# A hybrid decoder layer on eight cores: causal mask on GpSimd, softmax sums divided one turn later, transposes in ten turns

## The chip, the cores and the metric

The kernel runs on the 8 cores of one Trainium2 chip, in two dies of four. Each core takes one of the 8 sequences and runs the same program; the cores exchange nothing. The time is the device time of the slowest core, in microseconds (us). Each core has TensorE (PE, matrix products), VectorE (DVE), ScalarE (ACT), GpSimd (POOL) and SyncE (SP, which here only issues DMAs), working in parallel, each through its own instructions in order, and waiting for each other by semaphores.

## What is computed

One decoder layer on x (2048 x 1024 a core), with shift, scale and gate vectors from c:

```python
hn = rms_norm(x, g_mix) * (1.0 + sc1) + sh1
proj = hn @ w_in          # MoBA q/k/v (8 heads), FoX q/k/v (8 heads), forget logits
...
# MoBA: QK norm, partial rotary; each query sees its top-3 past blocks of 256 keys and its own, causal
# FoX: QK norm; causal softmax attention with a cumulative log-forget bias
    s = (jnp.einsum('bhqd,bhsd->bhqs', qc, kf) * scale
         + cq[..., :, None] - cum[..., None, :])
    s = jnp.where(k_pos[None, :] <= q_pos[:, None], s, NEG_INF)
    p = jax.nn.softmax(s, axis=-1)
...
x = x + gt1 * (o @ w_out)
hn = rms_norm(x, g_ffn) * (1.0 + sc2) + sh2
u = hn @ w_up             # then causal depthwise conv of width 3
x = x + gt2 * ((jax.nn.silu(a) * val) @ w_down)
```

## The kernel before

There are three stages: a front (norms, modulation, projections into `MQ MK MV FQ FK FV`), the attention over 16 heads one after the other, and the output and channel part (`RING`). The change lies in the attention.

A head's scores are computed with keys on the partitions and queries along the columns. For query chunk `c` (512 queries) and key tile `j` (128 keys) the part (c, j) has the columns from max(512c, 128j) to 512(c+1). `HEAD_BANKS` packs a head's parts into 34 PSUM banks of 512 columns; two banks make one turn, so a head has `SLOTS` = 17 turns and the kernel 272 (`n` = 17 x head + slot). The block-choice of MoBA and the forget bias ride along as extra rows of q and k (`SW` 72, `FW` 70). Where j >= 4c the first 128 columns are on the diagonal; there a second matmul adds `tribias_b` (-30000 above the diagonal) through the identity.

In turn n, TensorE runs: the scores of n (after exponential n-3 has freed the banks); in four turns of a head (slots 3, 5, 8, 13, table `TJ`) eight 128-column transposes each of the next head's q or k, into bank 7; and the PV matmuls of turn n - `LOOK` (LOOK 3), 128 keys by 65 columns each, 64 of v and one of ones whose result is the softmax sum. They gather a chunk in bank 6. ScalarE takes one exponential of 128x1024 a turn, from PSUM into one of `NPT` = 5 buffers `pt` (L925). When the last part of a chunk is in (`chunk_end`: slots 1, 4, 9 and 16), VectorE takes the reciprocal of the sums (L1175) and the product into `oN` (L970) straight from bank 6; TensorE may open the next chunk only then (`o_sb`). Parts of a later chunk that fall in the closing turn are put off by one turn. VectorE also copies the transposes out of bank 7 (`qk_evict`, L1165); TensorE waits for that (`qk_sb`) before the next transposes and before the next head.

SyncE issues, in this order around here: DMA transposes of `oN` into `oT` for each pair of heads; before pair 5 the eight loads of W_out into `stage` (each from the third on after an earlier one is scaled, `wout_sb`); before pair 6 nine loads of x, after all eight are scaled; before pair 7 seven more, after the last head's transposes. GpSimd scales W_out by the gate (L579), then issues the first three loads of w_up (L581), and has nothing else to do in the attention. The lines L598, L970 and L973 belong to helpers (matmul, tensor_tensor, tensor_scalar), so many different operations share them.

Of the kernel before, what the change touches and what calls it, by code (L numbers as in the profile page):

```python
# [29 lines left out]
def build_program():  # L30
# [412 lines left out]
    def pool_program(e):  # L443
# [11 lines left out]
        e.wait_ge(k_pool, 3)  # L455
        select(res1, ALU.is_ge, NEG, 1, -1).then_inc(k_pool, 1)
        e.wait_ge(k_pool, 6)
        e.tensor_copy(out=tribias_b, in_=res1).then_inc(k_pool, 1)
# [137 lines left out]
    def pe_program(e):  # L596
# [14 lines left out]
        def qk_transposes(hg, grp):  # L611

            QS, KS, VS, W, h = head_cfg(hg)
            src = QS if grp // 2 == 0 else KS
            if hg == 8 and grp == 0:

                e.wait_ge(gain_sb, 32)
                e.wait_ge(pads, 14)
                e.wait_ge(cum_sb, 27)
            for s_ in range(8):  # L620
                last = e.transpose(out=pbank_bf(7)[0:W, s_ * 128:(s_ + 1) * 128],  # L621
                                   in_=src[:, (grp % 2) * 8 + s_, h, 0:W], identity=ident_b)
            last.then_inc(qk_ps, 1)
# [740 lines left out]
```

## Time and profile before

| | |
|---|---|
| time, median of 3 runs | 1066.64 us (1065.4 to 1068.71) |
| profiled execution | 1066.96 us |
| its span, slowest core (3) | 1065.4 us |
| spans of the eight cores | 1057.6 to 1065.4 us |
| busy, share of the span | PE 94%, DVE 59%, ACT 53%, POOL 23% |
| attention, core 3 | 266.65 to 529.46 us |

The trace is that of the slowest core; other cores can be asked for by number. The 1.56 us between span and time lie around the first and last instruction. Matmuls are pipelined, so a busy TensorE need not be at its peak, and "busy" is only a first hint; what counts is which wait ends last. "Granted clock" 1.00 is TensorE's upper level of 2.4 GHz, 0.50 is 1.2 GHz.

### The profile page before, as it was taken

The numbers are of one execution on the slowest core, as the hardware profiler recorded it, in microseconds if no ns is written. First come the engines' busy times: TensorE is split into PE (matmuls) and PEld (weight loads), VectorE is DVE, ScalarE is ACT, GpSimd is POOL, SyncE is SP. The second block draws the span as 40 slices with busy tenths as digits, with TensorE's granted clock in tenths as the row PEclk, the third lists the DMA queues.
The fourth block names the chain that finished last, engine by engine and source line by source line (L and its number), as shares of the span: only waits on it lengthen the run. The fifth ranks groups of instructions, "written<-read, shape, count | busy, mean of one in ns | idle before, by whom it ended". The sixth has DMA issues, their size and how long they took to land.

```text
span 1065.4 us, 21827 instructions; the slowest of 8 cores (1057.6 to 1065.4 us)
## 1 busy us (share of the span) xinstructions
PE 1005.6 (94%) x7646; PEld 543.1 (51%) x7646; DVE 630.8 (59%) x969; ACT 566.2 (53%) x762; POOL 245.4 (23%) x288
## 2 busy tenths in 40 slices
PE   0599999999999999999999999999999999999998
PEld 0455555444666666766555544444444444444443
DVE  2467346678343323323156689984897559866985
ACT  3377335344999999999644644420444014511430
POOL 1134545633000000430000024430233103310330
PEclk9899999999899999999699999999999999999999
DMA  9982447411001111494500034320342103220215
GB/s 252 296 245 60 80 81 120 80 21 21 10 14 22 22 18 22 125 219 111 148 2 1 1 80 119 60 41 1 77 102 40 21 1 100 60 40 8 72 79 237
DMA packets 35081, 82.75 MB, mean 78 GB/s; under 512 B 19488, under 2 KB 19488, under 8 KB 32544
## 3 DMA queue, kind: packets, MB, share of 16 engines
q1 hardware_dynamic: 29648, 55.13, 17.0%
q0 software_dynamic: 5328, 26.23, 14.6%
q8 instruction: 65, 1.06, 0.4%
q14 instruction: 40, 0.33, 0.1%
HBM read 94.99 MB, written 8.39 MB: 97 GB/s over the span
## 4 chain that ended last, share of the span: by engine, by line
PE 79%; DVE 8%; issue 6%; DMA 4%; ACT 2%; DVEq 0%; SPq 0%; ACTq 0%
PE psum L598 68%; PE psum L769 7%; DVE arena L1228 5%; DMA arena<-w_ada 4%; DVE arena L970 2%; PE psum L621 2%; PE psum L647 1%; PE psum L813 1%; ACT arena L925 1%; DVE arena L1175 1%; DVE arena L1219 0%; ACT arena L893 0%; DVE arena L1047 0%; PE psum L711 0%; ACT arena L866 0%
## 5 line engine op out<-in xcount | busy, mean ns | idle before, releaser
L598 PE MATMUL psum<-arena 128*128 128x512 bf16 (+10 forms) x4638 | 898.4, 343 | 47.6 <-DVE arena L1019 36.1
L598 PEld LDWEIGHTS psum<-arena 128*128 128x128 bf16 (+4 forms) x4638 | 390.1, 99 | 448.0 <-issue 72.5
L925 ACT ACTIVATE arena<-psum 128x1024 bf16<-128x1024 f32 x272 | 252.7, 1078 | 10.1 <-PE psum L598 9.1
L1228 DVE SCALAR_TENSOR_TENSOR arena<-psum,arena 128x1023 f32<-128x1023 f32 (+1 forms) x176 | 224.7, 1280 | 32.8 <-ACT arena L962 22.7
L970 DVE TENSOR_TENSOR arena<-psum,arena 128x1024 f32<-128x1024 f32 (+7 forms) x254 | 174.2, 701 | 111.0 <-PE psum L598 94.6
L592 POOL TENSOR_TENSOR arena<-arena 128x1024 bf16<-128x1024 f32 x44 | 107.9, 2452 | 452.9 <-ACT arena L928 248.4
L962 ACT ACTIVATE arena<-psum,arena 128x1024 f32<-128x1024 f32 x88 | 105.8, 1202 | 78.5 <-PE psum L598 63.6
L769 PEld LDWEIGHTS psum<-arena 128*128 128x128 bf16 x2176 | 99.5, 99 | 53.0 <-issue 19.2
L769 PE MATMUL psum<-arena 128*128 128x65 bf16 x2176 | 113.5, 196 | 7.7 <-DVE arena L970 6.4
L961 ACT ACTIVATE arena<-psum 128x2 f32<-128x2 f32 x44 | 7.6, 172 | 185.0 <-PE psum L598 179.7
L1175 DVE RECIPROCAL arena<-psum 128x4 f32<-128x4 f32 x64 | 11.7, 183 | 150.5 <-PE psum L769 150.3
L1047 DVE TENSOR_REDUCE arena<-arena 128x8 f32<-128x512 f32 x64 | 43.6, 682 | 28.2 <-ACT arena L893 28.1
L579 POOL TENSOR_TENSOR arena<-arena 128x1024 bf16<-128x1024 f32 x8 | 18.8, 2357 | 175.2 <-PE psum L769 170.5
L1165 DVE COPY arena<-psum 70x1024 bf16<-70x1024 bf16 (+1 forms) x60 | 41.2, 686 | 17.5 <-PE psum L621 16.3
L928 ACT ACTIVATE arena<-arena 128x1024 f32<-128x1024 f32 x44 | 46.2, 1049 | 9.1 <-DVE arena L1228 9.1
L893 ACT ACTIVATE arena<-psum 128x512 f32<-128x512 f32 x64 | 37.5, 586 | 24.3 <-PE psum L598 23.3
L887 ACT ACTIVATE arena<-arena 128x8 f32<-128x8 f32 x64 | 19.1, 298 | 49.4 <-DVE arena L1047 49.4
L621 PEld LDWEIGHTS psum<-arena 128*72 128x72 bf16 (+1 forms) x512 | 35.0, 114 | 11.7 <-issue 0.8
L621 PE MATMUL psum<-arena 128*72 128x128 bf16 (+1 forms) x512 | 39.9, 221 | 0.0
L1228 DVE SCALAR_TENSOR_TENSOR arena<-arena 128x2 f32<-128x2 f32 x88 | 31.4, 357 | 12.8 <-ACT arena L962 7.8
L934 ACT ACTIVATE arena<-arena 128x1024 bf16<-128x1024 f32 x16 | 16.9, 1057 | 37.4 <-DVE arena L970 37.4
L970 DVE TENSOR_TENSOR arena<-arena 128x1024 bf16<-128x1024 f32 (+8 forms) x53 | 35.4, 667 | 2.2
(89 smaller groups left out, 387.4 us busy)
## 6 DMA issues: line engine op xcount, KB each, us to landing
arena<-x SPq DMA_DIRECT2D x32, 512.0 KB, 11.0
arena<-w_up POOLq DMA_DIRECT2D x22, 512.0 KB, 5.6
arena<-w_down SPq DMA_DIRECT2D x22, 512.0 KB, 4.6
arena<-w_ada SPq DMA_DIRECT2D x4, 2048.0 KB, 30.3
arena<-w_ada POOLq DMA_DIRECT2D x8, 1024.0 KB, 8.0
out<-arena SPq DMA_DIRECT2D x15, 512.0 KB, 2.7
arena<-w_in POOLq DMA_DIRECT2D x6, 1024.0 KB, 8.3
arena<-w_out SPq DMA_DIRECT2D x8, 512.0 KB, 3.7
```

Source lines behind the costliest of these rows:

```text
L592: e.tensor_tensor(out=hT[:, m % NHT, half * HW_:(half + 1) * HW_], in0=ca[uc % 2], in1=cv[uc % 2], op=ALU.mult).then_inc(hT_sb, 1)
L598: return e.matmul(out, lhsT=lhsT, rhs=rhs, start=start, stop=stop)
L621: last = e.transpose(out=pbank_bf(7)[0:W, s_ * 128:(s_ + 1) * 128], in_=src[:, (grp % 2) * 8 + s_, h, 0:W], identity=ident_b)
L769: last = e.matmul(pbank(6)[:, col:col + VW], lhsT=pt[m_ % NPT][:, o_ + qi * 128:o_ + (qi + 1) * 128], rhs=VS[:, j, h, :], start=opens and ...
L893: e.activation(out=sq_s[o % 2], in_=pbank((n - 1) % 4), func=AF.Square).then_inc(sq_sb, 1)
L925: e.activation(out=pt[n % NPT], in_=psum[:, ((n + 2) % 3) * 1024:((n + 2) % 3) * 1024 + 1024], func=AF.Exp).then_inc(p_sb, 1)
L928: e.activation(out=ca[uc % 2], in_=ca[uc % 2], func=AF.Silu).then_inc(act_sb, 1)
L962: e.activation(out=cbuf, in_=ring_buf(u), func=AF.Identity, bias=cbv[:, ch:ch + 1], scale=cw[:, 2, ch:ch + 1]).then_inc(c2_sb, 1)
L970: return e.tensor_tensor(out=out, in0=in0, in1=in1, op=op)
L1047: e.tensor_reduce(out=ss8[o % 2], in_=sq_s[o % 2].rearrange("p (h d) -> p h d", h=8), axis=AX.X, op=ALU.add).then_inc(ss8_sb, 1)
L1165: e.tensor_copy(out=dstT[0:W, half * 1024:(half + 1) * 1024], in_=pbank_bf(7)[0:W, 0:1024]).then_inc(qk_sb, 1)
L1228: return e.scalar_tensor_tensor(out=cbuf[:, c_lo:c_hi], in0=src, scalar=cw[:, q_, ch:ch + 1], in1=cbuf[:, c_lo:c_hi], op0=ALU.mult, op1=AL ...
```

## The change

- **Mask.** `tribias_b`, its three set-up instructions and the second matmul of each diagonal part go. GpSimd zeroes the upper triangle in the exponentials instead, in place in `pt`, by `affine_select`: a single block of 128 columns or two at once where both lie in the buffer at a fitting distance (`DIAG`). Ten selects a head: a pair and a single in slots 0 and 16, a pair in 1 and 4, two pairs in 9, a single in 3 and 8. PV of a turn with a mask waits for `msk_sb`. `LOOK` goes from 3 to 4 and `NPT` from 5 to 6.
- **Sums.** At a chunk's end VectorE copies the 4 x 65 columns raw into `o_raw` (`o_sb`, which frees bank 6); reciprocal and product follow one turn later from there (`on_sb`).
- **Transposes.** The 32 of a head are spread over ten turns, `T_TURNS`; eight still share the bank before a copy.
- **W_out** is scaled by VectorE in turns 2, 7, 12 and 16 of heads 11 and 12 (`WOUT_AT`).
- **Loads of w_up:** two at turn 4, the third after the attention.

```diff
-    LOOK = 3
+    LOOK = 4
...
-    TJ = {}
-    for hg in range(15):
-        for grp in range(4):
-            TJ[SLOTS * hg + (3, 5, 8, 13)[grp]] = (hg + 1, grp)
...
+    T_TURNS = [(0, 0, 4), (1, 4, 8), (3, 8, 10), (5, 10, 13), (7, 13, 16), (10, 16, 20),
+               (11, 20, 24), (13, 24, 27), (14, 27, 29), (15, 29, 32)]
+    TJ = {SLOTS * hg + q_: (hg + 1, t0, t1) for hg in range(15) for (q_, t0, t1) in T_TURNS}
...
+    WOUT_AT = {SLOTS * h_ + q_: p_ for p_, (h_, q_) in enumerate(itertools.product((11, 12), (2, 7, 12, 16)))}
...
         # GpSimd
-        for p_ in range(8):
-            e.wait_ge(wout_in[p_ % 2], 16 * (p_ // 2 + 1))
...
-            e.tensor_tensor(out=woutb[:, p_, :], in0=stage[p_ % 2], in1=gtb[:, 0:1024], op=ALU.mult).then_inc(wout_sb, 1)
-        for m in range(3):
-            e.dma_start(out=wupb[m], in_=wup_v[:, m]).then_inc(wup_in[m], 16)
+        for n in range(NSL):
+            if n == 4:
+                for m in range(2):
+                    e.dma_start(out=wupb[m], in_=wup_v[:, m]).then_inc(wup_in[m], 16)
+            if DIAG[n]:
+                e.wait_ge(p_sb, n + 1)
+            for (a_, b_) in DIAG[n]:
+                if b_ is None:
+                    select(pt[n % NPT][:, a_:a_ + 128], ALU.is_ge, 0.0, 1, -1).then_inc(msk_sb, 1)
+                else:
+                    two = pt[n % NPT][:, a_:2 * b_ - a_].rearrange("p (b c) -> p b c", b=2)[:, :, 0:128]
+                    e.affine_select(out=two, in_=two, pattern=[[0, 2], [1, 128]], compare_op=ALU.is_ge, fill=0.0, base=0,
+                                    channel_multiplier=-1).then_inc(msk_sb, 1)
+        e.wait_ge(pv_ps, NSL)
+        e.dma_start(out=wupb[2], in_=wup_v[:, 2]).then_inc(wup_in[2], 16)
...
         # TensorE
-                                  True, not diag)
-                        if diag:
-                            last = mm(bank[:, o_:o_ + 128], ident_b, tribias_b, False, True)
+                                  True, True)
...
                 e.wait_ge(p_sb, m + 1)
+                if DIAG[m]:
+                    e.wait_ge(msk_sb, MASKED[m])
...
         # VectorE
-                e.reciprocal(out=rden[k % 2], in_=ob[:, :, 64]).then_inc(den_sb, 1)
...
-                tt(oN[p_ % 2][:, 4 * c:4 * c + 4, (hg % 2) * 64:(hg % 2) * 64 + 64], ob[:, :, 0:64],
-                   rden[k % 2].unsqueeze(2).to_broadcast([128, 4, 64]), ALU.mult).then_inc(o_sb, 1)
+                e.tensor_copy(out=o_raw[k % 2], in_=pbank(6)[:, 0:4 * VW].rearrange("p (q d) -> p q d", q=4)).then_inc(o_sb, 1)
+            if n in TJ and TJ[n][2] % 8 == 0:
+                qk_evict(TJ[n][0], TJ[n][2] // 8 - 1)
+            if n in WOUT_AT:
...
+                tt(woutb[:, p_, :], stage[p_ % 2], gtb[:, 0:1024], ALU.mult).then_inc(wout_sb, 1)
+            for (hg, c) in (closed(n - LOOK - 1) if n > LOOK else []):
...
+                e.reciprocal(out=rden[k % 2], in_=o_raw[k % 2][:, :, 64]).then_inc(den_sb, 1)
...
+                tt(oN[p_ % 2][:, 4 * c:4 * c + 4, (hg % 2) * 64:(hg % 2) * 64 + 64], o_raw[k % 2][:, :, 0:64],
+                   rden[k % 2].unsqueeze(2).to_broadcast([128, 4, 64]), ALU.mult).then_inc(on_sb, 1)
```

TensorE, slots 8 and 9 of a MoBA head before: scores (first row of each group of L598), with the masks as the 128x128 that follow, the transposes (L621) and PV (L769; 128x65).

```order
L598 MATMUL psum<-arena 128x512 [waits p_sb]
L598 MATMUL psum<-arena 128x512
L598 MATMUL psum<-arena 128x128
L621 MATMUL psum<-arena 72x128 [waits qk_sb]
L621 MATMUL psum<-arena 72x128 x7
L769 MATMUL psum<-arena 128x65 [waits p_sb,o_sb]
L769 MATMUL psum<-arena 128x65 x11
L598 MATMUL psum<-arena 128x384 [waits p_sb]
L598 MATMUL psum<-arena 128x128 x3
L598 MATMUL psum<-arena 128x256
L598 MATMUL psum<-arena 128x128
```

The same two slots of the changed kernel (scores L623, PV L796):

```order
L623 MATMUL psum<-arena 128x512 [waits p_sb]
L623 MATMUL psum<-arena 128x512
L796 MATMUL psum<-arena 128x65 [waits p_sb,msk_sb]
L796 MATMUL psum<-arena 128x65 x3
L623 MATMUL psum<-arena 128x384 [waits p_sb]
L623 MATMUL psum<-arena 128x128
L623 MATMUL psum<-arena 128x256 x2
L796 MATMUL psum<-arena 128x65 [waits p_sb,o_sb]
L796 MATMUL psum<-arena 128x65 x11
```

The eight transposes ahead of slot 9's scores are gone (three stand in slot 7), so are the five masks, and the PV matmuls that open the chunk stand behind these scores instead of ahead of them.

VectorE at two chunk ends before: the copy of transposes, then reciprocal and product from PSUM.

```order
L1165 COPY arena<-psum 72x1024 [waits qk_ps,s_ps]
L1175 RECIPROCAL arena<-psum 128x4 [waits pv_ps,o_sb]
L970 TENSOR_TENSOR arena<-psum,arena 128x4x64 [waits den_sb,oT_in01]
L1165 COPY arena<-psum 72x1024 [waits qk_ps,s_ps]
L1175 RECIPROCAL arena<-psum 128x4 [waits pv_ps,o_sb]
L970 TENSOR_TENSOR arena<-psum,arena 128x4x64 [waits den_sb,oT_in02]
```

And in the changed kernel, where a raw copy (L1202) comes first:

```order
L1192 COPY arena<-psum 72x1024 [waits qk_ps,s_ps]
L1202 COPY arena<-psum 128x260 [waits pv_ps,on_sb]
L1216 RECIPROCAL arena<-arena 128x4 [waits o_sb]
L997 TENSOR_TENSOR arena<-arena 128x4x64 [waits den_sb,oT_in02]
L1192 COPY arena<-psum 72x1024 [waits qk_ps,s_ps] x2
```

Only the copy stands between the last PV of a chunk and the first of the next; reciprocal and product read SBUF alone.

## Rows read from the trace of the kernel before

**Rows 1.** Windows, core 3: us, busy of PE, PEld, DVE, ACT, POOL, clock, DMA.
```profile
266.65:529.40 262.75, 253.37 (x3533) 179.39 (x3533) 84.60 (x214) 252.62 (x272) 20.65 (x12) 0.96 0.30 72
```
**Rows 2.** Timeline of ACT, core 3: start, us, engine, line, idle before.
```profile
266.65 3.77 ACT L925 ACTIVATE arena<-psum 128x1024 bf16<-128x1024 f32 x4
...
274.15 18.66 ACT L925 ACTIVATE arena<-psum 128x1024 bf16<-128x1024 f32 x20 [0.71 <-PE psum L598]
...
340.75 15.69 ACT L925 ACTIVATE arena<-psum 128x1024 bf16<-128x1024 f32 x17 [0.15 <-PE psum L598]
356.68 15.69 ACT L925 ACTIVATE arena<-psum 128x1024 bf16<-128x1024 f32 x17 [0.24 <-PE psum L598]
...
500.36 12.94 ACT L925 ACTIVATE arena<-psum 128x1024 bf16<-128x1024 f32 x14 [0.22 <-PE psum L598]
...
521.24 1.02 ACT L925 ACTIVATE arena<-psum 128x1024 bf16<-128x1024 f32 x1 [0.27 <-PE psum L598]
...
528.44 1.02 ACT L925 ACTIVATE arena<-psum 128x1024 bf16<-128x1024 f32 x1 [0.59 <-PE psum L598]
```
**Rows 3.** Timeline of PE, core 3, slots 8 to 11 of head 4.
```profile
338.63 0.61 PE L621 MATMUL psum<-arena 128*72 128x128 bf16 x8
339.40 0.52 PE L769 MATMUL psum<-arena 128*128 128x65 bf16 x12 [0.17 <-DVE arena L970]
339.76 0.84 PE L598 MATMUL psum<-arena 72*128 72x384 bf16 x8
...
340.68 0.60 PE L598 MATMUL psum<-arena 72*128 72x512 bf16 x2
...
341.36 0.60 PE L598 MATMUL psum<-arena 72*128 72x512 bf16 x2
```
**Rows 4.** Windows of PE alone, core 3: us, busy, granted clock, DMA share, GB/s.
```profile
266.65:274.00 7.35, 7.19 (x60) 0.57 0.01 2
282.40:490.00 207.60, 200.47 (x2915) 1.00 0.31 70
508.90:512.00 3.10, 2.07 (x20) 0.99 1.02 345
512.00:529.50 17.50, 17.01 (x151) 0.51 0.42 90
```
**Rows 5.** The same view of core 0, last head.
```profile
509.70:512.80 3.10, 2.06 (x21) 1.00 1.03 250
512.80:524.50 11.70, 9.77 (x151) 1.00 0.67 176
```
**Rows 6.** Timeline of ACT, core 0, the last exponentials.
```profile
517.09 7.44 ACT L925 ACTIVATE arena<-psum 128x1024 bf16<-128x1024 f32 x8 [0.25 <-PE psum L598]
```
**Rows 7.** Spans and mean granted clock of two cores.
```profile
core 0: 1060.6 us, clock 0.995
...
core 3: 1065.4 us, clock 0.981
```
**Rows 8.** Groups by line and form, core 3: busy us, mean ns, idle before.
```profile
L970 DVE TENSOR_TENSOR arena<-psum,arena 128x256 bf16<-128x256 f32 x64 | 27.2, 425 | 10.0 <-DVE arena L1175 8.3
...
L471 POOL TENSOR_TENSOR arena<-arena 128x256 f32<-128x256 f32 x2 | 1.5, 734 | 0.3 <-DMA arena<-smalls 0.2
...
L445 POOL TENSOR_SCALAR_AFFINE_SELECT arena<-arena 128x128 f32<-128x128 f32 x3 | 0.8, 295 | 0.0
```
**Rows 9.** Timeline of DVE and POOL, core 3, in the channel part.
```profile
643.35 1.22 DVE L970 TENSOR_TENSOR arena<-arena 128x1024 bf16<-128x1024 f32 x1
643.59 3.18 POOL L592 TENSOR_TENSOR arena<-arena 128x1024 bf16<-128x1024 f32 x1 [2.57 <-DVE arena L1228]
...
674.74 2.34 POOL L592 TENSOR_TENSOR arena<-arena 128x1024 bf16<-128x1024 f32 x1 [2.56 <-DVE arena L1228]
```
**Rows 10.** Waits, core 3, 266 to 530 us: total, times, longest.
```profile
PE psum L769 <- DVE arena L970: 6.4, 27, 0.7
```
**Rows 11.** Timeline of ACT, core 6, the first exponentials.
```profile
268.34 3.77 ACT L925 ACTIVATE arena<-psum 128x1024 bf16<-128x1024 f32 x4
```

More of the change, by code:

```diff
@@ L1 @@
+import itertools
 import numpy as np
@@ L159, in build_program @@
     kt = [sb(B3.take(4096), 2048, BF16) for _ in range(2)]
-    NPT = 5
-    pt = [sb(B3.take(2048), 1024, BF16) for _ in range(NPT - 1)]
-    pt.append(sb(t2_o + 3 * 4096, 1024, BF16))
+    NPT = 6
+    pt = [sb(B3.take(2048), 1024, BF16) for _ in range(4)]
+    pt += [sb(t2_o + 8192 + 2048 * q_, 1024, BF16) for q_ in range(2)]
     oN = [sb(B3.take(4096), 2048, BF16).rearrange("p (i d) -> p i d", i=NT) for _ in range(2)]
     assert B3.p <= slab_o
+    o_raw = [sb(t2_o + 12288 + 1040 * q_, 260, F32).rearrange("p (q d) -> p q d", q=4) for q_ in range(2)]
     OT_O = (LIMIT - 8 * T * 2) // 64 * 64
@@ L290, in build_program @@
             first_job.setdefault((n // SLOTS, job[2]), job)
-    TJ = {}
-    for hg in range(15):
-        for grp in range(4):
-            TJ[SLOTS * hg + (3, 5, 8, 13)[grp]] = (hg + 1, grp)
+    T_TURNS = [(0, 0, 4), (1, 4, 8), (3, 8, 10), (5, 10, 13), (7, 13, 16), (10, 16, 20),
+               (11, 20, 24), (13, 24, 27), (14, 27, 29), (15, 29, 32)]
+    TJ = {SLOTS * hg + q_: (hg + 1, t0, t1) for hg in range(15) for (q_, t0, t1) in T_TURNS}
     TURNS = max(TJ) + 1
-    t_before = {n: sum(1 for n_ in TJ if n_ < n) + 4 for n in TJ}
+    DIAG = []
+    for n in range(NSL):
+        offs = []
+        for b_ in range(2):
+            o_ = b_ * 512
+            for (c, j) in HEAD_BANKS[2 * (n % SLOTS) + b_]:
+                if j >= 4 * c:
+                    offs.append(o_)
+                o_ += min(512, 512 * (c + 1) - 128 * j)
+        DIAG.append([])
+        while offs:
+            a_ = offs.pop(0)
+            b_ = offs[0] if offs and 2 * offs[0] - a_ <= 1024 else None
+            if b_ is not None:
+                offs.pop(0)
+            DIAG[n].append((a_, b_))
+    MASKED = list(itertools.accumulate(len(d) for d in DIAG))
+    WOUT_AT = {SLOTS * h_ + q_: p_ for p_, (h_, q_) in enumerate(itertools.product((11, 12), (2, 7, 12, 16)))}
     def span(c, j):
@@ L454, in pool_program @@
         select(tri_f, ALU.is_ge, 0.0, 1, -1).then_inc(k_pool, 1)
[L455 to L458, printed above, removed]
+        e.wait_ge(k_pool, 4)
         e.tensor_copy(out=ident_b, in_=ident_f).then_inc(k_pool, 1)
@@ L572, in pool_program @@
                         gain(n - 3)
-        for p_ in range(8):
-            e.wait_ge(wout_in[p_ % 2], 16 * (p_ // 2 + 1))
-            if p_ == 0:
-                e.wait_ge(pv_ps, 8 * SLOTS)
-                e.wait_ge(mod_sb, 12)
-            e.tensor_tensor(out=woutb[:, p_, :], in0=stage[p_ % 2], in1=gtb[:, 0:1024], op=ALU.mult).then_inc(wout_sb, 1)
-        for m in range(3):
-            e.dma_start(out=wupb[m], in_=wup_v[:, m]).then_inc(wup_in[m], 16)
+        for n in range(NSL):
+            if n == 4:
[12 more added lines that the diff above has]
+        e.dma_start(out=wupb[2], in_=wup_v[:, 2]).then_inc(wup_in[2], 16)
         for uc, (m, half) in enumerate(UNITS):
@@ L609, in ada, with qk_transposes @@
             return last
-        def qk_transposes(hg, grp):
+        def qk_transposes(hg, t0, t1):
             QS, KS, VS, W, h = head_cfg(hg)
[L614 to L623, printed above, removed]
-        e.wait_ge(k_pool, 15)
+            for t_ in range(t0, t1):
+                last = e.transpose(out=pbank_bf(7)[0:W, (t_ % 8) * 128:(t_ % 8 + 1) * 128],
+                                   in_=(QS, KS)[t_ // 16][:, t_ % 16, h, 0:W], identity=ident_b)
+            return last
+        e.wait_ge(k_pool, 12)
         e.wait_ge(k_dve, 2)
@@ L752, in pe_program @@
             if n in TJ:
-                e.wait_ge(qk_sb, t_before[n])
-                qk_transposes(*TJ[n])
+                hg, t0, t1 = TJ[n]
+                if hg == 8 and t0 == 0:
+                    e.wait_ge(gain_sb, 32)
+                    e.wait_ge(pads, 14)
+                    e.wait_ge(cum_sb, 27)
+                if t0 % 8 == 0:
+                    e.wait_ge(qk_sb, 4 * hg + t0 // 8)
+                last = qk_transposes(hg, t0, t1)
+                if t1 % 8 == 0:
+                    last.then_inc(qk_ps, 1)
             m = n - LOOK
```

27 lines of the change are left out of this document (14 added, 13 removed).

## The prediction, made before the changed kernel ran

> **What bounds the kernel now.** I read in this order: the page for where time lies, the cores for who ends last, then the attention stage alone. It runs from ScalarE's first exponential at 266.65 us to the end of the last at 529.46 us (core 3); every line of the change but a few set-up instructions acts there. TensorE is the busiest engine on the page, which suggests that its work is the bound. The windows say less: over the stage TensorE is busy 253.37 of 262.75 us and ScalarE 252.62 [rows 1], so both look full, and one must ask who waits for whom. In ScalarE's timeline [rows 2] the 17 exponentials of a head stand as one block of 15.69 us, and the next block begins 15.93 us after the last. In a block nothing is idle: (15.69 - 1.02) / 16 = 0.917 us from one to the next. In TensorE's timeline [rows 3] a plain turn (two score matmuls, 8 PV matmuls) starts 0.68 us after the one before it (340.68 to 341.36). So ScalarE is the bound nearly everywhere, and TensorE makes it wait only where its turns are fat. I count 272 x 0.917 = 249.4 us, with 0.1 for the last one's length 249.5, against 262.8. The 13.3 us between are what can be won on core 3, and lie in three places:
> - Start: the seventh exponential begins at 274.15 instead of 266.65 + 6 x 0.917 = 272.15, so 2.0 us.
> - Middle: from 274.15 to 500.36 there are 241 exponentials, 221.0 us at 0.917, but 226.2 us passed, so 5.2 us: about 0.25 a head and a few larger ones.
> - Last head: from 500.36 the 25 left take 29.1 us instead of 23.0, so 6.1 us. Here TensorE's granted clock is 0.51 [rows 4], the lower of its two levels (1.2 GHz). Core 0 stays at 1.00 there [rows 5], and its last eight exponentials pass without a gap, to 524.53 [rows 6].
>
> So core 3, which sets the time, is late by the clock: it ends 4.8 us behind core 0 [rows 7]. Behind the stage nothing differs: last exponential to end is 1065.4 - 529.46 = 535.9 us on core 3 and 1060.6 - 524.53 = 536.1 on core 0.
>
> **Part 1, the mask leaves TensorE.** 256 matmuls of 128x128 go. A group's mean of 223 ns is latency; what one costs in the stream is the turn of slot 9, 0.84 us busy for eight matmuls, against 0.60 for two [rows 3]: 0.24 / 4 = 0.06 us for each of its four masks (its two further score pieces counted at nothing). So 16 x 0.06 = 1.0 us a head of TensorE time, which off the path is worth nothing by itself.
> GpSimd gets 160 selects, 6 pairs and 4 singles a head. A single 128x128 took 0.295 us [rows 8]; a pair of 256 columns is not in the trace. Lower bound 0.295; upper bound 0.734, GpSimd's product of two operands of 256 columns [rows 8], which reads twice as much. I take 0.45, nearer the select, the same operation. The wait that this adds: PV of turn m now queues behind the mask of m, and behind it in TensorE's queue stand the scores of the next turn, for which ScalarE waits. With LOOK 4 instead of 3, PV(m) comes behind the scores of m+4, and these behind the end of exponential m+1: 0.92 us, plus 0.43 of scores, gives 1.35 us from the end of exponential m. Slot 9, the worst, needs 2 x 0.45 + about 0.1 of handover = 1.0 us: hidden by 0.35. At the upper bound it is 1.56, late by 0.2, which TensorE's slack of 0.24 in every plain turn (0.917 - 0.68) takes up. Slots 16, 0 and 1 follow each other with 0.75, 0.75 and 0.45 us, each under the 0.917 of a turn. Cost in the middle: 0. At the end there is no cover: behind the last exponential TensorE has only its last PV matmuls, and these now wait for a pair and a single. Cost 0.7.
>
> A VectorE operation with two operands in SBUF can hold GpSimd up. GpSimd's product of 1024 columns takes 2.34 us alone, but 3.18 when it starts 0.24 us into VectorE's 1.22 us product of two SBUF operands [rows 9]: 0.84 us longer, near the 0.98 that were left of it. The change makes more such operations: 64 products of the divided sums (0.43 us, as now) and 8 of W_out (1.22 us). The former fall about a turn after a copy, away from slot 9's masks. Of the eight, those at turn 2 can push the mask of slot 0 back by 0.4 us, inside the 0.6 us it has left. I take 0, at most 8 x 0.5 = 4 us.
> The Trainium skill, page "SBUF — State Buffer" (section "Who interferes with whom"), says the same of the cause: two SBUF inputs on VectorE contend with a GpSimd instruction that reads SBUF, and the loser is blocked for the whole instruction. The trace agrees by the 0.84 us above. It speaks against the change; the sum goes by the rows.
>
> **Part 2, raw copies.** A chunk's reciprocal, a handover and its product (0.425) give way, ahead of the next chunk, to one copy of 260 columns; nearest row that same product of 256 columns from PSUM [rows 8]. TensorE waited 6.4 us in 27 places for the product [rows 10]. The wait shrinks by the reciprocal and the handover; it pays only where it stands ahead of a late score. VectorE's load grows by 64 x 0.43 + 8 x 1.22 = 37 us on 84.6 [rows 1]: half idle still.
>
> **Part 3, transposes in ten turns.** The gap of each head stands before the exponential of slot 9: ScalarE waits 0.15 us until 340.75 for the scores that TensorE began at 339.76. Ahead of these: eight transposes, 0.17 us of waiting for VectorE, 12 PV matmuls, and then the four masks of slot 9 [rows 3]. Eight transposes take some 0.6 us (338.63 to 339.40, less the 0.17). Now three stand at turn 7 and none at 8 and 9; the masks (0.24) and the wait (0.17) are gone too. About 0.8 us of relief against a lateness of 0.15 to 0.25: the gap goes. Next fattest are turns 10 and 11, four transposes (0.3) on 0.68: just over a turn, with two turns of scores in hand. Turn 15's copy (0.69) is due at the next head's first scores, two turns on, with 0.2 in hand.
> Middle: of 5.2 us I keep 0.5.
>
> **Part 4, W_out and DMAs.** On GpSimd the eight products lay beside all else. Now the last is at turn 220, about 266.65 + 1.6 + 220 x 0.917 = 470 us, and the nine loads of x queued behind it on the SP queue go then; seven more follow at turn 253, near 500. They are needed from 523 on, one by one. Cost 0. Two w_up loads go to the start, where the DMAs are idle (0.01) [rows 4]; the third waits for the stage's end and is needed only when all 16 output tiles are through. GpSimd's three set-up instructions hide behind the weights' load.
>
> **Part 5, the start.** TensorE is at the low clock from 266 to about 273 us (0.57 in that stretch) [rows 4], after waiting for VectorE. There a turn costs 1.29. Masks go (8 x 0.1), but eight transposes now stand ahead of turns 1 and 2 instead of behind turn 3. Following the queue I get 1.2 to 2.0 us of loss, take 1.6.
>
> **Part 6, the clock in the last head.** That head has no transposes. TensorE is busy 83% of it on core 0 [rows 5] and 97% in the heads before [rows 4], and on core 3 the clock fell at 512 us, after 3.1 us with 2.07 busy, though core 0 had 2.06 of 3.10 and kept it. At 1.2 GHz exponentials are 1.29 us apart (1.02 and 0.27 of waiting, the row of 521.24) [rows 2]. The change takes masks away, so the head is emptier still, but also the two long waits for VectorE at its start. I see nothing that makes the fall rarer over all. If it comes at the same place, 12 turns lose 12 x (1.29 - 0.917) = 4.5 us instead of 6.1, since the masks and waits that made some turns longer are gone.
>
> **Sum, core 3 with the clock's fall.** 249.5 + 1.6 (start) + 0.5 (middle) + 4.5 (last head) = 256.1 instead of 262.8: 6.7 less. The end costs 0.7. Net 6.0. The profiled execution took 1066.96 us, 1.56 over its span and 0.3 over the median of 1066.64; 1066.96 - 6.0 = **1061.0 us**.
>
> **Rivals.**
> (a) No core's clock falls in the last head. Then the latest starter decides, core 6, 268.34 us [rows 11]: 268.34 + 249.5 + 2.1 + 536.0 + 0.7 = 1056.6 span, 1058.2 us. For: seven of eight cores keep it. Against: all three timed runs and the profiled one lie at 1065.4 or above, and core 0's span with the 1.56 around it would be 1062.2. Chance 0.28; forecast 0.46.
> (b) The gaps stay in part: slot 9's masks, VectorE's operations or turn 15's copy come late, or the change does not free the scores it means to. Half of 5.2 us kept: 1063 to 1064. Chance 0.11.
> (c) Masks take 1.2 us a pair. Slots 16, 0 and 1 then need 1.8 + 1.8 + 1.2 us in two turns and what is in hand; each head is late by 0.5 to 1 us more: 1067 to 1072. It begins above the 0.73 of the upper bound. Against: the select's row of 0.295. Chance 0.05.
> (d) The slower side: TensorE's clock falls in the middle heads. A head at 1.2 GHz costs TensorE 17 x 1.29 + 32 x 0.107 = 25.3 us against 15.6: 38% of any such time is lost. Three falls of 17 us, as long as core 3's, give 3 x 6.5 = 19 us: 1080. It decides from 23 us at the low clock. For: a head's TensorE time falls by 1.0 + 0.5 us of 15.5. Against: no core falls from 282 to 490 us now, though each head has three turns in a row without transposes, as thin as the new ones; and a head keeps its 32 transposes, more evenly spread. Chance 0.10.
> The Trainium skill, page "TensorE: Matmul & The Clock Gate" (section "What's actually happening"), has the low clock as the default state and activity as what releases it; the trace agrees by the clock of 0.57 at the start and 1.00 after [rows 4]. By that rule alone (d) is likelier than I make it.
>
> **Numbers.** About 0.3%, 3.2 us, is what a measurement here can tell from no change: faster is under 1063.4, slower above 1069.8. Forecast and (a) lie under it but for 0.04; with 0.02 of (b) that is 0.72 faster. The rest of (b), 0.09, with 0.04 of (c) and that 0.04: 0.17 same. (d) and 0.01 of (c): 0.11 slower. Range 1057 to 1067: its lower end is (a) with a better start, its upper end leaves out (d) and most of (c).
>
> **What would show it.** Blocks of exponentials without the 0.25 us before slot 9, first to last 252 us on a core with full clock; single and pair selects at 0.3 and 0.45 us; no long wait of PV for GpSimd but at the stage's end; no wait of TensorE over 0.3 us for VectorE; x landed by 520. Wrong if ScalarE's gaps stay, if TensorE waits for GpSimd in every head, or if the clock is below 1.00 between 282 and 490 us.

## The result, and the profile of the changed kernel

| | before | changed |
|---|---|---|
| time, median of 21 interleaved runs | 1071.73 us | 1063.87 us |
| ratio of the times | | 0.9945, 95% interval 0.9932 to 0.9958 |
| profiled execution: time, span | 1066.96, 1065.4 us | 1066.16, 1064.6 us |
| spans of its eight cores | 1057.6 to 1065.4 us | 1056.3 to 1064.6 us |

The kernel is 0.55% faster. The forecast of 1061.0 us on 1066.64 was a ratio of 0.9947. The kernel before ran slower in these 21 runs than in its first three, so the ratio is the number to read (it leaves disturbed executions out, the medians do not): forecast and result agree in it. Their terms agree less.

The page of the changed kernel, slowest core (5): busy time and share of the span, then groups of section 5 (busy, mean ns, idle before).

```profile
PE 986.7 (93%) x7390; PEld 522.2 (49%) x7390; DVE 666.8 (63%) x1041; ACT 564.0 (53%) x762; POOL 284.1 (27%) x437
...
L603 POOL TENSOR_SCALAR_AFFINE_SELECT arena<-arena 128x256 bf16<-128x256 bf16 x96 | 41.3, 439 | 121.2 <-ACT arena L952 121.2
...
L1202 DVE COPY arena<-psum 128x260 f32<-128x260 f32 x64 | 27.4, 429 | 51.5 <-PE psum L796 50.4
...
L467 POOL TENSOR_SCALAR_AFFINE_SELECT arena<-arena 128x128 bf16<-128x128 bf16 (+1 forms) x66 | 19.6, 298 | 74.5 <-ACT arena L952 74.5
```

A pair of selects takes 0.439 us in the mean, a single one 0.298, the raw copy 0.429: the three durations that the sum had bounded.

ScalarE's timeline of core 5 (start, length, exponentials in one block, idle before) answers [rows 2]:

```profile
271.19 5.66 ACT L952 ACTIVATE arena<-psum 128x1024 bf16<-128x1024 f32 x6
...
284.70 170.76 ACT L952 ACTIVATE arena<-psum 128x1024 bf16<-128x1024 f32 x186 [0.70 <-PE psum L623]
456.47 15.69 ACT L952 ACTIVATE arena<-psum 128x1024 bf16<-128x1024 f32 x17 [1.01 <-PE psum L623]
472.90 53.54 ACT L952 ACTIVATE arena<-psum 128x1024 bf16<-128x1024 f32 x58 [0.74 <-PE psum L623]
```

186 exponentials in one block, (170.76 - 1.02) / 185 = 0.9175 us apart: the stop of 0.25 us a head is gone. Two remain in the middle, 1.01 and 0.74 us, and after 472.90 there is none, where core 3 lost 6.1 us before. The stage, from the start of the first exponential to the end of the last, is 526.44 - 271.19 = 255.3 us, with 3.4 of loss at the start, 2.0 in the middle and 0.3 at the end. On the other cores it is the same picture: two stops of 1.74 to 1.76 us together on each of the eight, none in the last head, stage 252.4 to 255.4 us (mean 253.8) against 256.7 to 262.8 (mean 258.4) before. Behind it the gain shrinks: the rest, from the last exponential to the core's last instruction, is 536.9 us on core 0 and 537.9 to 539.0 on the seven others, against 535.7 to 536.6. The stage is 4.6 us shorter in the mean, and the rest 2.1 longer. (In this execution the stage also began later, at 268.6 us in the mean and at 271.19 on core 5, against 267.1; in the runs below the mean is 267.0 to 268.3, but for the run of the spare matmuls, where two cores begin some 20 us later.)

TensorE waits for VectorE more than before: 16.2 us in 52 places for the raw copy, against 6.4 in 27 for the product [rows 10]. Only in heads 11 to 13 does ScalarE lose anything behind head 0.

```profile
PE psum L796 <- DVE arena L1202: 16.2, 52, 1.2
```

The **stops in the middle**, and the end, in core 5's timeline of all engines:

```profile
447.34 1.75 POOL L603 TENSOR_SCALAR_AFFINE_SELECT arena<-arena 128x256 bf16<-128x256 bf16 x1 [0.27 <-ACT arena L952]
...
447.61 1.21 DVE L997 TENSOR_TENSOR arena<-arena 128x1024 bf16<-128x1024 f32 x1
...
449.59 0.40 PE L796 MATMUL psum<-arena 128*128 128x65 bf16 x8 [0.62 <-POOL arena L467]
...
453.38 1.21 DVE L997 TENSOR_TENSOR arena<-arena 128x1024 bf16<-128x1024 f32 x1
454.51 0.42 DVE L1202 COPY arena<-psum 128x260 f32<-128x260 f32 x1
455.08 0.53 PE L796 MATMUL psum<-arena 128*128 128x65 bf16 x12 [1.24 <-DVE arena L1202]
...
525.67 0.41 PE L796 MATMUL psum<-arena 128*128 128x65 bf16 x8 [0.50 <-ACT arena L952]
526.57 0.41 POOL L603 TENSOR_SCALAR_AFFINE_SELECT arena<-arena 128x256 bf16<-128x256 bf16 x1 [5.65 <-ACT arena L952]
526.92 0.29 POOL L467 TENSOR_SCALAR_AFFINE_SELECT arena<-arena 128x128 bf16<-128x128 bf16 x1
527.36 0.60 PE L796 MATMUL psum<-arena 128*128 128x65 bf16 x8 [1.29 <-POOL arena L467]
```

At turn 7 of heads 11 and 12 a product of W_out (1.21 us) stands in VectorE's queue ahead of the raw copy due in turn 8. The copy ends at 454.93, the PV matmuls that open the next chunk have waited for it 1.24 us, and the scores behind them are late. Five turns earlier (447.34) the product of turn 2 holds up a pair of masks: 1.75 us instead of 0.41; TensorE waits 0.62, and no exponential is late. The Trainium skill, page "SBUF — State Buffer" (section "Who interferes with whom"), has this as an exclusive lock of GpSimd against VectorE's two-operand SBUF forms; the trace agrees by the 1.75.

At the end TensorE waits 1.29 us for the last masks, and its clock (the column after POOL) falls:

```profile
282.00:490.00 208.00, 189.19 (x2734) 129.59 (x2733) 102.91 (x242) 204.96 (x224) 48.71 (x132) 0.99 0.21 51
490.00:517.00 27.00, 24.78 (x355) 16.57 (x354) 11.18 (x27) 27.00 (x31) 6.21 (x17) 1.00 0.60 181
517.00:526.40 9.40, 7.79 (x116) 5.08 (x114) 2.07 (x6) 9.40 (x11) 1.06 (x3) 1.00 0.81 211
526.40:531.00 4.60, 3.64 (x17) 1.69 (x18) 1.03 (x3) 0.04 (x1) 1.20 (x3) 0.63 0.31 30
```

The last head runs at 1.00, where core 3 fell to 0.51 before [rows 4]; behind the last exponential the clock is 0.63 in 4.6 us. Core 0 keeps 1.00 there, and is the one whose rest is 536.9 us.

### The profile page after: what moved, and what is told of

It reads as the page before. It is cut to its first block, busy times and chain, and to the rows that moved or that the text cites. A ratio compares the mean times of both kernels' runs of the same rounds, so it can differ in the third digit from the quotient of the medians.

```text
span 1064.6 us, 21822 instructions; the slowest of 8 cores (1056.3 to 1064.6 us)
## 1 busy us (share of the span) xinstructions
PE 986.7 (93%) x7390; PEld 522.2 (49%) x7390; DVE 666.8 (63%) x1041; ACT 564.0 (53%) x762; POOL 284.1 (27%) x437
## 4 chain that ended last, share of the span: by engine, by line
PE 75%; DVE 10%; issue 7%; DMA 4%; ACT 3%; SPq 0%; DVEq 0%; POOL 0%; ACTq 0%; POOLq 0%
PE psum L623 64%; PE psum L796 6%; DVE arena L1267 5%; DMA arena<-w_ada 4%; PE psum L640 2%; DVE arena L1202 2%; ACT arena L952 1%; PE psum L666 1%; DVE arena L997 1%; DVE arena L1192 1%; PE psum L840 1%; DVE arena L1258 0%; ACT arena L920 0%; DVE arena L1074 0%; PE psum L730 0%
## 5 line engine op out<-in xcount | busy, mean ns | idle before, releaser
L623 PE MATMUL psum<-arena 128*128 128x512 bf16 (+9 forms) x4382 | 883.6, 350 | 53.9 <-DVE arena L1046 40.2
L623 PEld LDWEIGHTS psum<-arena 128*128 128x128 bf16 (+4 forms) x4382 | 371.1, 99 | 446.8 <-issue 80.2
L617 POOL TENSOR_TENSOR arena<-arena 128x1024 bf16<-128x1024 f32 x44 | 107.9, 2453 | 385.6 <-ACT arena L955 248.6
L997 DVE TENSOR_TENSOR arena<-psum,arena 128x1024 f32<-128x1024 f32 (+6 forms) x190 | 147.1, 795 | 101.7 <-PE psum L623 95.2
L796 PE MATMUL psum<-arena 128*128 128x65 bf16 x2176 | 111.8, 195 | 19.5 <-DVE arena L1202 16.2
L796 PEld LDWEIGHTS psum<-arena 128*128 128x128 bf16 x2176 | 93.2, 98 | 53.2 <-issue 39.2
L997 DVE TENSOR_TENSOR arena<-arena 128x256 bf16<-128x256 f32 (+8 forms) x125 | 72.5, 584 | 11.9 <-DVE arena L1216 8.5
L603 POOL TENSOR_SCALAR_AFFINE_SELECT arena<-arena 128x256 bf16<-128x256 bf16 x96 | 41.3, 439 | 121.2 <-ACT arena L952 121.2
L640 PEld LDWEIGHTS psum<-arena 128*72 128x72 bf16 (+1 forms) x512 | 45.9, 114 | 32.7 <-issue 3.6
L1202 DVE COPY arena<-psum 128x260 f32<-128x260 f32 x64 | 27.4, 429 | 51.5 <-PE psum L796 50.4
L640 PE MATMUL psum<-arena 128*72 128x128 bf16 (+1 forms) x512 | 54.8, 221 | 0.0
L467 POOL TENSOR_SCALAR_AFFINE_SELECT arena<-arena 128x128 bf16<-128x128 bf16 (+1 forms) x66 | 19.6, 298 | 74.5 <-ACT arena L952 74.5
```

The source lines that it names most:

```text
L617: e.tensor_tensor(out=hT[:, m % NHT, half * HW_:(half + 1) * HW_], in0=ca[uc % 2], in1=cv[uc % 2], op=ALU.mult).then_inc(hT_sb, 1)
L623: return e.matmul(out, lhsT=lhsT, rhs=rhs, start=start, stop=stop)
L640: last = e.transpose(out=pbank_bf(7)[0:W, (t_ % 8) * 128:(t_ % 8 + 1) * 128], in_=(QS, KS)[t_ // 16][:, t_ % 16, h, 0:W], identity=ident_b)
L796: last = e.matmul(pbank(6)[:, col:col + VW], lhsT=pt[m_ % NPT][:, o_ + qi * 128:o_ + (qi + 1) * 128], rhs=VS[:, j, h, :], start=opens and ...
L997: return e.tensor_tensor(out=out, in0=in0, in1=in1, op=op)
L1202: e.tensor_copy(out=o_raw[k % 2], in_=pbank(6)[:, 0:4 * VW].rearrange("p (q d) -> p q d", q=4)).then_inc(o_sb, 1)
```

## Experiments

Each is the changed kernel with the edit shown. From the third on all have W_out at turn 9 as well, and are compared with the first. Stage and rest are as above, for eight cores each. Of most versions one or two executions were made, so their times are single ones; what they show is read from the traces.

### W_out's products two turns later

```diff
-    WOUT_AT = {SLOTS * h_ + q_: p_ for p_, (h_, q_) in enumerate(itertools.product((11, 12), (2, 7, 12, 16)))}
+    WOUT_AT = {SLOTS * h_ + q_: p_ for p_, (h_, q_) in enumerate(itertools.product((11, 12), (2, 9, 12, 16)))}
```

> The changed kernel with the W_out products of turn 7 moved to turn 9 of heads 11 and 12, nothing else. Theory: the two gaps of 1.01 and 0.74 us that every core shows before the exponential of slot 10 in heads 11 and 12 come from VectorE's 1.21 us product standing ahead of the raw copy of chunk 1 (slot 4, due in turn 8), so that TensorE waits 1.2 us to open the next chunk. Then both gaps go, ScalarE has none between head 1 and the end, and the stage is 1.75 us shorter on every core. Rival: the gaps come from GpSimd's masks of slots 8 and 9 held up by the product's two operands in SBUF; then they stay or move, since the product at turn 9 is nearer to slot 9's masks.

1061.37 us median of 6 runs, ratio to before 0.9941 (0.9925 to 0.9958). The stops of 1.75 us are gone on six cores, 0.30 is left on cores 0 and 4; stage 250.5 to 254.1 us. ScalarE on core 3:

```profile
273.32 243.38 ACT L952 ACTIVATE arena<-psum 128x1024 bf16<-128x1024 f32 x265 [0.16 <-PE psum L623]
```

265 of 272 in one block. The product at turn 7 was the cause of both stops. In the time the 1.75 us cannot be told from the changed kernel's, since the intervals overlap; in the traces they are plain.

### The last turn's masks left out

```diff
-            for (a_, b_) in DIAG[n]:
+            for (a_, b_) in (DIAG[n] if n < NSL - 1 else []):
...
-                if DIAG[m]:
+                if DIAG[m] and m < NSL - 1:
                     e.wait_ge(msk_sb, MASKED[m])
```

> The changed kernel without the mask of the very last turn (head 15, slot 16), which leaves that part of the computation out. Theory: from the last exponential to the end the changed kernel takes 536.9 us on the one core that keeps its clock and 537.9 to 539.0 on the others, against 535.7 to 536.6 before, since TensorE waits 1.29 us for the mask (0.8 of it net) and its clock falls in that hole. Without the mask: 535.7 to 536.6 on all eight cores and granted clock 1.00 in the 6 us behind the stage. Rival: the growth comes from the later loads of x or of w_up; then it stays at 537.9 to 539.0.

One execution, 1063.37 us. The masks of the very last turn are not applied here, nothing else is left out. The rest is 535.8 to 536.4 us on all eight cores, as before the change; W_out's stops stay (1.72 to 1.77). Core 5 behind the stage, clock after POOL:

```profile
520.00:525.00 5.00, 4.39 (x33) 2.31 (x34) 1.03 (x3) 0.88 (x1) 0.55 (x1) 1.00 0.15 15
525.00:530.00 5.00, 5.00 (x24) 2.25 (x23) 2.52 (x3) 2.79 (x5) 0.00 (x0) 1.00 0.68 122
```

So the later loads of x and w_up cost nothing there, and what the end had become longer hangs on the last masks: against 536.0, the mean before, 0.9 us on core 0, where the clock held, and 1.9 to 3.0 on the others. How much of that is the wait and how much the clock, the spare matmuls below tell.

### Each select issued twice

```diff
+                    select(pt[n % NPT][:, a_:a_ + 128], ALU.is_ge, 0.0, 1, -1).then_inc(m2_sb, 1)
+                    m2n[0] += 1
+                    e.wait_ge(m2_sb, m2n[0])
                     select(pt[n % NPT][:, a_:a_ + 128], ALU.is_ge, 0.0, 1, -1).then_inc(msk_sb, 1)
...
+                        last.then_inc(msk_sb if w_ else m2_sb, 1)
```

> W_out at turn 9, and every select issued twice, the second after the first has ended (it changes nothing), so that a pair costs 0.95 us and a single 0.7. Theory of the prediction: slot 9 is due in 1.35 us and now needs 2.0; TensorE is late by 0.65, made up within three turns, so ScalarE's gaps from head 1 on stay under 0.3 us a head (under 4 us in all), and the time behind the last exponential grows by another 0.8 us. Rival: GpSimd is near its limit already; each head loses 1 us or more, over 14 us in all.

One execution: 1083.06 us, stage 263.6 to 275.5, 11 to 23 us more, core by core. The theory of under 4 us is wrong. Where the time went is in the windows of core 0 (PE, PEld, DVE, ACT, POOL, clock):

```profile
320.00:400.00 80.00, 72.39 (x1060) 49.63 (x1057) 34.62 (x81) 79.61 (x87) 35.99 (x103) 1.00 0.10 20
...
440.00:480.00 40.00, 35.89 (x400) 23.34 (x397) 20.62 (x38) 31.82 (x33) 16.81 (x39) 0.76 0.22 68
```

In the heads of 320 to 400 us doubled masks cost little: ScalarE is idle 0.4 of 80 us, and its blocks go at 0.932 to 0.934 us an exponential on every core for 0.918, so 0.25 us a head. In heads 11 and 12 it is 31.82 of 40, at a clock of 0.76. There W_out's products stand; on core 3, where the clock held at 1.00, the timeline shows what starts it:

```profile
446.83 1.93 POOL L469 TENSOR_SCALAR_AFFINE_SELECT arena<-arena 128x128 bf16<-128x128 bf16 x2
...
447.40 1.21 DVE L1007 TENSOR_TENSOR arena<-arena 128x1024 bf16<-128x1024 f32 x1
...
448.91 0.40 PE L806 MATMUL psum<-arena 128*128 128x65 bf16 x8 [0.83 <-POOL arena L469]
...
449.89 1.02 ACT L962 ACTIVATE arena<-psum 128x1024 bf16<-128x1024 f32 x1 [0.42 <-PE psum L633]
```

Two single selects, 0.71 us together elsewhere, take 1.93 while VectorE multiplies W_out: longer by 1.22, the product's own length. TensorE waits 0.83 us for selects twice within 1.7 us, and on five cores its clock goes down (0.69 to 0.79 from 440 to 480; 0.96 on a sixth). On cores 2, 3, 6 and 7 the clock falls again in the last head, with 2.8 to 3.3 us of stops there. Four turns of distance all but cover masks of double length; they do not cover these and a product of VectorE together.

### Transposes in four turns again, and masks on TensorE again

```diff
-    T_TURNS = [(0, 0, 4), (1, 4, 8), (3, 8, 10), (5, 10, 13), (7, 13, 16), (10, 16, 20),
-               (11, 20, 24), (13, 24, 27), (14, 27, 29), (15, 29, 32)]
+    T_TURNS = [(3, 0, 8), (5, 8, 16), (8, 16, 24), (13, 24, 32)]
```

> One part undone, with W_out at turn 9 as in the run called e1: the transposes again eight at a time in slots 3, 5, 8 and 13. Theory: the gap of 0.15 to 0.25 us a head in front of slot 9 needed the eight transposes, the four masks and the wait for VectorE together; with two of the three gone TensorE is late by less than its hand of two turns, and ScalarE's gaps from head 1 on stay under 1 us in all. Rival: the transposes alone made the gap; then 0.15 to 0.25 a head come back, 3 us.

One execution, 1068.0 us. Stage 255.9 to 258.4 us (mean 256.9) against 250.5 to 254.1 (mean 252.4) with ten turns. Only 1.1 to 1.3 us in the middle of it stands in stops long enough to be listed; the rest is in the blocks. ScalarE on core 3:

```profile
281.20 158.39 ACT L951 ACTIVATE arena<-psum 128x1024 bf16<-128x1024 f32 x170 [0.49 <-PE psum L622]
```

(158.39 - 1.02) / 169 = 0.931 us each, on all eight cores 0.930 to 0.934, where the version with W_out moved has 0.918 to 0.919. 17 x 0.013 = 0.22 us a head: a loss of the old size is back, but not in the old place. The rows that end with slots 9, 10 and 11 of head 4 (core 3) show where:

```profile
341.66 2.85 ACT L951 ACTIVATE arena<-psum 128x1024 bf16<-128x1024 f32 x3
343.49 2.15 ACT L951 ACTIVATE arena<-psum 128x1024 bf16<-128x1024 f32 x2
344.61 1.94 ACT L951 ACTIVATE arena<-psum 128x1024 bf16<-128x1024 f32 x2
```

They end at 344.51, 345.64 and 346.55: the exponential of slot 10 comes 1.13 us behind that of slot 9, the next 0.91. Taken from end to end over heads 1 to 9 and all cores, the loss is 0.27 us a head, 0.19 of it before slot 10 and 0.07 before slot 7. In the kernel before it was 0.36, of which 0.35 before slot 9; in the changed kernel it is nought.

```diff
-                                  True, True)
+                                  True, not diag)
+                        if diag:
+                            last = mm(bank[:, o_:o_ + 128], ident_b, tribias_b, False, True)
...
-                if DIAG[m]:
-                    e.wait_ge(msk_sb, MASKED[m])
...
-            for (a_, b_) in DIAG[n]:
+            for (a_, b_) in []:
```

> One part undone, with W_out at turn 9: the mask is added by a second matmul on TensorE again and GpSimd does none. Theory: gaps from head 1 on under 1 us in all; behind the last exponential no wait for GpSimd, so 535.7 to 536.6 us to the end and granted clock 1.00 there. So this version should be shorter by 1 to 2 us than the run called e1: GpSimd's mask gains nothing here. Rival: the masks on TensorE make the gap; 3 us come back in the middle.

One execution: 1065.48 us; stage 254.8 to 258.9 (mean 256.9), rest 535.8 to 536.6 (mean 536.1, against 537.9). Again on core 3:

```profile
333.80 79.25 ACT L956 ACTIVATE arena<-psum 128x1024 bf16<-128x1024 f32 x85 [0.28 <-issue]
```

(79.25 - 1.02) / 84 = 0.931 once more, 0.931 to 0.933 on all cores. Here the loss, 0.32 us a head, lies before slots 0 and 1 (0.24), where masks and four transposes meet, and slot 7 (0.06). The rows that end with slots 0, 1 and 2 of head 3 end at 317.64, 318.65 and 319.57, the second 0.1 us late:

```profile
315.58 2.06 ACT L956 ACTIVATE arena<-psum 128x1024 bf16<-128x1024 f32 x2
316.61 2.04 ACT L956 ACTIVATE arena<-psum 128x1024 bf16<-128x1024 f32 x2
317.63 1.94 ACT L956 ACTIVATE arena<-psum 128x1024 bf16<-128x1024 f32 x2
```

So the stop of slot 9 goes with either part (under 0.02 us is left there), but either part alone, with `LOOK` 4, leaves 0.3 us a head at other slots; both together clear the head. The masks' move is worth 4.5 us in the stage and costs 1.8 at the end.

### The raw copy undone

```diff
-                e.tensor_copy(out=o_raw[k % 2], in_=pbank(6)[:, 0:4 * VW].rearrange("p (q d) -> p q d", q=4)).then_inc(o_sb, 1)
+                ob = pbank(6)[:, 0:4 * VW].rearrange("p (q d) -> p q d", q=4)
+                e.reciprocal(out=rden[k % 2], in_=ob[:, :, 64]).then_inc(den_sb, 1)
+                e.wait_ge(den_sb, k + 1)
...
+                tt(oN[p_ % 2][:, 4 * c:4 * c + 4, (hg % 2) * 64:(hg % 2) * 64 + 64], ob[:, :, 0:64],
+                   rden[k % 2].unsqueeze(2).to_broadcast([128, 4, 64]), ALU.mult).then_inc(on_sb, 1)
...
-                        e.wait_ge(o_sb, k)
+                        e.wait_ge(on_sb, k)
```

> One part undone, with W_out at turn 9: no raw copy; reciprocal and product read PSUM and stand ahead of the next chunk, as before. Theory: TensorE's waits for VectorE grow by about 0.35 us at each chunk's opening, but ScalarE's gaps from head 1 on stay under 1 us in all. Rival: the wait was the cause; 2 us or more of gaps come back.

One execution: 1089.83 us, stage 277.2 to 284.4 us (mean 280.4), 28 us more. Waits of core 0 (total, times, longest), 266 to 540 us, and two of its windows:

```profile
PE psum L796 <- DVE arena L997: 35.9, 58, 0.8
...
ACT arena L952 <- PE psum L623: 19.5, 49, 1.2
```

```profile
400.00:440.00 40.00, 33.59 (x498) 23.31 (x499) 11.87 (x28) 38.09 (x41) 8.03 (x23) 1.00 0.12 19
440.00:480.00 40.00, 34.72 (x450) 23.58 (x448) 15.38 (x29) 34.45 (x37) 9.06 (x20) 0.87 0.26 74
```

TensorE waits 0.62 us for the product in 58 of 64 chunks; before the change it was 6.4 us in 27 [rows 10]. In the kernel before, `LOOK` 3 has every chunk opened in turns 3, 5, 8 and 13 of a head, just where `TJ` puts eight transposes ahead of the PV [rows 3]. With `LOOK` 4 the openings lie in turns 4, 6, 9 and 14, and of these only 14 has transposes ahead, two of them, so little covers the wait. (That reading is from the order, not from a run of its own.) The other windows show two costs: at a clock of 1.00 ScalarE is idle 1.9 of 40 us, and where the clock is 0.87 it is 5.6. In the middle of the stage the clock falls on all eight cores, on six of them between 294 and 364 us, away from W_out; with the raw copy it falls there on none. So in this order the raw copy is not a small extra. How much of the 28 us is due to `LOOK` 4 and how much to the transposes' new places is not shown.

### LOOK 3 instead of 4

```diff
-    LOOK = 4
+    LOOK = 3
```

> W_out at turn 9, LOOK 3 instead of 4, so that PV comes one turn earlier behind its mask. Theory: the cover of 1.35 us is mostly the fourth turn of LOOK; with three the mask is due 0.43 us after its exponential, and each masked turn makes TensorE wait 0.1 to 0.6 us. ScalarE's gaps then come back, 1 to 6 us in the middle. Rival: TensorE has slack enough for that too, and LOOK 4 was not needed; gaps under 0.5 us.

One execution: 1062.59 us, stage 251.3 to 254.5, stops of 0.18 in the middle, and on core 2 alone 0.62 before turn 248 and 0.81 in the last head, where the clock fell. TensorE waited for pairs of masks 4.4 us in 14 places on core 5, and the scores came in time all the same. The fourth turn of distance is a reserve that this kernel hardly uses.

### Mending the end, and the start

```diff
+                    if n == 1:
+                        for w_ in range(8):
+                            mm(pbank(6), ident_b, q0T[:, 0:512], True, True)
...
+                if m in (NSL - 2, NSL - 1):
+                    for w_ in range(2 if m == NSL - 2 else 6):
+                        mm(pbank(7), ident_b, woutb[:, 0, 0:512], True, True)
                 e.wait_ge(p_sb, m + 1)
```

> Three repairs at once on the changed kernel: W_out's products of turn 7 at turn 9; spare 128x512 matmuls on TensorE (two and six) in the hole before the last two PV groups; eight spare ones in the hole of 2 us before the second turn's scores, where TensorE waits for VectorE. Theory: the clock falls because TensorE idles in those two holes, so with them filled it stays at 1.00 at the start of the attention (gaps of ScalarE in head 0 from 0.5 to 2.9 us down to under 0.5) and behind it (tail 536.9 or less on all cores), and the stage loses 1.75 us more: 3.5 to 5 us less than the changed kernel, 1058.5 to 1060. Rival: spare matmuls do not hold the clock, or cost time themselves; then only the 1.75 us come, 1062.

Ratio to before 0.9931 (0.991 to 0.9951), in the time not to be told from W_out's move alone (0.9941). The traces tell more, of cores 0 to 3: stage 249.8 and 249.9 us without any stop on two, 1.1 and 2.3 us of stops at the start on cores 0 and 1. The rest is 536.6 to 537.0 on the four, clock 1.00, as here on core 3:

```profile
516.70:522.00 5.30, 5.30 (x32) 1.00 0.42 55
```

(Of the other four, which have the same rest, two reach the stage some 20 us late.) With spare matmuls in the hole the clock holds, and what is left over 536.0 is the masks' wait alone, 0.6 to 1.0. The other 1.1 to 2.2 us on seven cores of the changed kernel were the clock's. With W_out moved and no spare matmuls the same split shows by itself: 536.6 and 536.7 on the two cores whose clock stayed at 1.00, 538.1 to 538.5 on the six where it fell. The last version keeps the masks of the last turn on TensorE as well, and has two spare matmuls before each of the last two PV groups, nine before the second turn's scores and two before the fourth's:

```diff
+                        diag = j >= 4 * c and n == NSL - 1
...
+                        if diag:
+                            last = mm(bank[:, o_:o_ + 128], ident_b, tribias_b, False, True)
```

> The run called e8, and the mask of the very last turn added on TensorE, two spare matmuls ahead of each of the last two PV groups, nine and two in the holes of the start. Theory: no gap in ScalarE but at the start of cores whose clock still falls; 249.8 us of stage and 536.0 behind it on most cores, 0.8 less than e8 behind the stage; 1056.5 to 1058.5 us, 0.5% under the changed kernel. Rival: the clock still falls somewhere on one of eight cores in each run, and since the slowest core counts, 1059 to 1061.

**1057.34 us** median of 4 runs (1056.79 to 1058.46), ratio to before 0.9885 (0.9858 to 0.9912): faster than both kernels, as the intervals do not overlap. ScalarE's one block on core 3, and its windows behind the stage:

```profile
266.23 249.85 ACT L968 ACTIVATE arena<-psum 128x1024 bf16<-128x1024 f32 x272
```

```profile
490.00:516.08 26.08, 24.18 (x343) 15.64 (x343) 8.87 (x23) 26.08 (x29) 4.79 (x13) 1.00 0.57 163
516.08:522.00 5.92, 5.84 (x35) 2.81 (x35) 2.26 (x4) 0.00 (x1) 0.55 (x1) 1.00 0.62 101
```

All 272 exponentials without a stop, 249.85 us: the 249.5 of ScalarE's own rate. No core has a stop at the start; four have 0.3 to 1.1 us in the middle, at the start of head 14, whose cause is open. The rest is 535.8 to 536.7.

## Why the prediction came out, point by point

- **Bound: right.** ScalarE at 0.917 us a turn was the floor, and 249.85 us is reached once every stop is filled. The loss of a head was read too low, though: 0.25 us is the idle that the timeline lists, while 15.93 us from block to block is 0.34 over 17 x 0.917.
- **Part 3, and "Middle: of 5.2 us I keep 0.5": the slot-9 stops went; the sum was made for slot 9 alone.** It had 0.8 us of relief there against 0.25 of lateness, and at slot 9 either part does suffice. But with the transposes spread and the masks back 0.3 a head stays before slots 0, 1 and 7, and with the masks gone and four turns before 10 and 7. That only both parts clear a head, the text did not see. The middle lost 2.0 us and not 0.5, by another cause:
- **Part 4, "Cost 0" for W_out on VectorE: wrong, 1.75 us listed, 2.0 in all, on every core.** I asked what VectorE's load would be and where its products meet GpSimd's masks, and not what stands behind a 1.21-us product in VectorE's own queue: the raw copy for which TensorE waits. Moving it two turns took the stops away. The DMA half of this part held: without the last masks the rest is as before.
- **Part 1, cost in the middle 0: right as built.** Selects as priced (0.298 for 0.295; 0.439 in the mean for 0.45). The lock was real: a pair of 1.75 us at turn 2, for which the text had 0.4 us of delay inside 0.6 of room. TensorE waited 0.62 and no exponential did. "Hidden by 0.35" gave the right sign, but not the distance to trouble: doubled selects cost 0.25 us in a plain head and 11 to 23 us in all.
- **Part 1, "At the end ... Cost 0.7": too small.** 0.9 us on core 0, 1.9 to 3.0 on the seven whose clock fell in the hole. Part 6 looked for the clock's fall inside the last head and not in the hole that the same masks make behind it.
- **Part 2: right in size (0.429), wrong in the wait, too low in weight.** The wait did not shrink but grew, to 16.2 us in 52 places, 1.24 us the longest, where the text had a wait over 0.3 as a sign of being wrong. "It pays only where it stands ahead of a late score" is true of the kernel before; once the new order uncovers the wait, it stands in nearly every chunk.
- **Part 5, start 1.6 us: missed on some cores.** Cores had 0.5 to 2.9 us of listed stops, and the slowest 3.4 in all. The three with the most are those where the clock stays low longer than before. Here are cores 5 and 7 from their first exponential on; what in the change does it is not shown.

```profile
271.20:284.80 13.60, 13.45 (x96) 0.50 0.42 78
269.30:282.90 13.60, 12.78 (x128) 0.75 0.57 72
```

- **Part 6, clock in the last head, 4.5 us: did not occur.** Its 1.00 from 490 to 526 on core 5 is above, and on no core of the changed kernel, or with W_out moved, did ScalarE stop in the last head. Why core 3 of the kernel before fell there and core 0 did not stays open.
- **Rivals.** (a) is the one that occurred: it had the last head right and the time not (1058.2), since W_out, the start and the end took back what it won. (b) no: no stop of slot 9 stayed. (c) no as built; the doubled masks show its mechanism, with W_out and the clock as the larger part. (d) no: the 0.99 from 282 to 490 is the end of the low stretch at the start (to 284.8). Its mechanism is real, though: with TensorE waiting 0.6 us in nearly every chunk, or with doubled masks, the clock does fall in middle heads.

So the ratio was met by luck as much as by reasoning: the terms have errors that cancel. On core 5 the forecast had 4.5 us for a clock that held; against it stand 1.8 more at the start, 1.5 in the middle, 0.3 in the last head and 1.5 at the end, 5.1 together, which leaves 0.6. The other 4.5 us between 1061.0 and the 1066.16 of this execution are its stage's later begin (271.19 for 266.65). It arises in the front, where the change only takes set-up instructions away; why this execution began later is not shown.

## What to carry to other kernels

Work that is put on a half-idle engine must be placed by that engine's queue: list for each new instruction what stands behind it there, and who waits for that. When a wait is moved to a stretch's end, price it by what the idle hole does to TensorE's clock, not by its own length; a few spare matmuls ahead of the wait kept the clock. And test the parts of a change one by one: here neither the masks' move nor the spread transposes cleared a head alone, and the raw copy that looked like the smallest part was worth 28 us beside them.

## What was not expected of the hardware

- TensorE's granted clock fell on seven of eight cores in a hole with waits of 0.50 and 1.29 us after 27 us at 1.00, and cost 1.1 to 2.2 us beyond the wait. With spare matmuls before the two waits it stayed at 1.00 on all eight. The Trainium skill, page "TensorE: Matmul & The Clock Gate" (section "What's actually happening"), has the low clock as the default that activity lifts; the trace agrees by 0.63 against 1.00 in that place.
- GpSimd's selects are held for the whole of a two-operand product of VectorE in SBUF: 1.93 us for 0.71, 1.75 for 0.41.
- TensorE's clock can fall in the middle of a full stage: with a wait of 0.62 us at nearly every chunk it did on all eight cores. On core 0 it was 0.87 from 440 to 480 us, and ScalarE lost 5.6 us there for 1.9 in 40 us at 1.00.
